# Mixing steps in another order, and eight own-row weight units multiplied in high and low parts

## What was changed

The same weight units and steps are put in another order in `mixing_order`. In the part shown, "GB0.2" now stands before `("DG", 0)`, and "GR1.3" and "GV0.3" at other places between the three GX steps. In `NATIVE_PARTS` the part 1 of SQ, GR, GA and BS is left out, so eight units (two blocks of each of the four) go through the splitting and `own_part` instead of `native_part`.

```diff
@@ -91,25 +91,25 @@
-      ("SP", 0), ("KS", 0), "SQ0.0", "SQ0.1", ("LA", 0), "SQ0.2", "SQ0.3", "SQ1.0", ("LG", 1), ("QT", 0),
...
-      ("ME", 2), ("PR", 3), "GR1.1", ("SC", 4), ("OT", 2), ("GP", 0), ("GP", 1), "GV0.2", ("EX", 4), ("AV", 3),
-      ("GP", 2), ("MM", 3), ("SC", 5), ("PR", 4), ("ME", 3), ("GE", 0), ("GX", 0), ("GX", 1), "GR1.2", "GR1.3",
-      ("OT", 3), ("EX", 5), ("TH", 0), ("AV", 4), "GV0.3", ("GX", 2), ("PS", 0), ("MM", 4), ("ME", 4),
-      ("PR", 5), "GB0.0", "GB0.1", ("DG", 0), ("KT", 0), ("OT", 4), ("LV", 0), ("AV", 5), ("LV", 1), "GV1.0",
-      ("MM", 5), "GB0.2", ("OX", 0), "GB0.3", ("ME", 5), ("LV", 2), ("OQ", 0), ("LV", 3), "GV1.1", "GB1.0",
-      "GB1.1", ("OX", 1), ("MM", 6), ("ME", 6), ("OT", 5), "GB1.2", "GB1.3", "GV1.2", ("MM", 7), "GA0.0",
-      "GA0.1", ("ME", 7), "GV1.3", "GA0.2", ("PS", 1), ("GM", 0), ("OQ", 1), ("OH", 0), "GA0.3", "GA1.0",
-      "GA1.1", ("OX", 2), "GA1.2", "GA1.3", "BS0.0", ("OQ", 2), ("OX", 3), ("TH", 1), "BS0.1", "BS0.2",
...
+      ("KS", 0), "SQ0.0", "SQ0.1", "SQ0.2", "SQ0.3", ("SP", 0), ("LA", 0), ("LG", 1), "SQ1.0", ("QT", 0),
...
+      ("ME", 2), ("PT", 3), ("PR", 3), "GV0.2", ("SC", 4), ("OT", 2), ("GP", 0), ("GP", 1), ("GP", 2), "GR1.1",
+      ("MM", 3), ("ME", 3), ("EX", 4), ("AV", 3), ("GE", 0), ("SC", 5), "GR1.2", ("GX", 0), ("GX", 1), "GV0.3",
+      ("PR", 4), ("PS", 0), "GR1.3", ("GX", 2), ("MM", 4), ("OT", 3), ("EX", 5), ("TH", 0), ("AV", 4),
+      ("ME", 4), "GB0.0", "GB0.1", "GB0.2", ("PR", 5), ("DG", 0), ("KT", 0), ("OT", 4), ("AV", 5), ("LV", 0),
+      ("LV", 1), "GV1.0", ("MM", 5), ("OX", 0), ("ME", 5), "GB0.3", ("LV", 2), "GV1.1", ("OQ", 0), ("LV", 3),
+      ("OX", 1), ("MM", 6), ("OQ", 1), "GB1.0", "GB1.1", "GB1.2", ("ME", 6), "GB1.3", "GV1.2", ("MM", 7),
+      "GA0.0", "GA0.1", ("GM", 0), ("ME", 7), "GV1.3", ("PS", 1), "GA0.2", "GA0.3", ("OX", 2), ("OT", 5),
+      ("OH", 0), ("TH", 1), "GA1.0", "GA1.1", ("OQ", 2), ("OX", 3), ("OQ", 3), ("GN", 0), "GA1.2", "GA1.3",
...
@@ -182,7 +182,7 @@
-NATIVE_PARTS = {"SQ": (1, 3), "GQ": (1, 3), "GR": (1, 3), "GA": (1, 3), "GB": (1, 3), "BS": (1, 3), "BG": (1, 3), "WO": (1, 3), "F2I": (3,)}
+NATIVE_PARTS = {"SQ": (3,), "GQ": (1, 3), "GR": (3,), "GA": (3,), "GB": (1, 3), "BS": (3,), "BG": (1, 3), "WO": (1, 3), "F2I": (3,)}
```

## The computation

```python
h = rmsnorm(x, norm_g)
gq, gk, gv, gr, glr, sq, sk, sv, gate_gla, gate_swa = in_projection(h, w_in)   # D_MODEL = 1024
q, k, v, la = gla_features(gq, gk, gv, glr, w_gate_up, b_gate)
s_gla, o_gla = gla_block(...)            # S_t = diag(alpha_t) S_{t-1} + k_t^T v_t ; o_t = q_t S_t
o_gla = rmsnorm(o_gla, gla_norm_g) * silu(gr)
o_swa, k_keep, v_keep = swa(sq, sk, sv, sinks)   # 16 heads of 64, window 128, softmax with sinks
merged = sigmoid(gate_gla) * (o_gla @ w_br_gla) + sigmoid(gate_swa) * (o_swa @ w_br_swa)
x = x + merged @ w_out
```

## Baseline

| | before |
|---|---|
| median of 3 runs | 701.48 us (699.66 to 758.85) |
| the profiled execution's own time | 701.32 us |
| its span on the slowest core (core 3) | 699.5 us |
| spans of cores 0 to 7 | 698.5, 694.7, 698.5, 699.5, 696.9, 698.7, 696.3, 693.2 us |
| mean granted clock of cores 0 to 7 | 0.990, 0.996, 0.988, 0.990, 0.991, 0.992, 0.991, 0.997 |
| TensorE busy | 687.3 us (98%) |
| VectorE, ScalarE, GpSimd busy | 386.5, 266.7, 227.7 us |
| chain that ended last | TensorE 89%, DMA 5%, VectorE 3% |
| DMA | 114.01 MB, mean 163 GB/s |

### Its profile

The page is one execution under the profiler, slowest core; times in us unless marked ns, Lnnn a source line. Parts: engine busy times, 40 slices in busy tenths (PEclk is TensorE's granted clock), DMA queues, the critical chain, the costliest instruction groups (busy, mean ns, idle before and its releaser), DMA issues.

```text
span 699.5 us, 8148 instructions; the slowest of 8 cores (693.2 to 699.5 us)
## 1 busy us (share of the span) xinstructions
PE 687.3 (98%) x3071; PEld 515.3 (74%) x3071; DVE 386.5 (55%) x575; ACT 266.7 (38%) x372; POOL 227.7 (33%) x100
## 2 busy tenths in 40 slices
PE   9999999999999999999999999999899999999996
PEld 5878888888888888888887866788677555566564
DVE  4668464645546461111122567848731877877896
ACT  4722223222222223222233535546123544655675
POOL 0135444443534444444334462542346000000000
PEclk9999999999999999999999999999699999999999
DMA  8633333333333233333333775533367999999993
GB/s 237 225 121 90 91 104 85 110 87 97 90 91 92 82 97 90 90 107 84 101 92 111 234 204 142 132 94 108 83 184 228 309 322 338 332 328 341 327 328 111
DMA packets 33911, 114.01 MB, mean 163 GB/s; under 512 B 4432, under 2 KB 5168, under 8 KB 33872
## 3 DMA queue, kind: packets, MB, share of 16 engines
q1 hardware_dynamic: 31936, 110.66, 52.1%
q10 hardware_dynamic: 1936, 2.82, 1.3%
HBM read 112.38 MB, written 1.18 MB: 162 GB/s over the span
## 4 chain that ended last, share of the span: by engine, by line
PE 89%; DMA 5%; DVE 3%; ACT 1%; issue 0%; ACTq 0%; DVEq 0%
PE bank L713 86%; DMA raw<-f 5%; PE norm_bank L713 1%; DVE lev L1665 1%; DVE wL L1323 1%; PE bank L816 1%; DVE lev L1664 1%; PE bank L966 1%; ACT lev L1238 0%; PE bank L959 0%; PE bank L1006 0%; ACT wH L1088 0%; PE bank L923 0%; PE bank L1035 0%; ACT fin_row L1187 0%
## 5 line engine op out<-in xcount | busy, mean ns | idle before, releaser
L707 POOL TENSOR_TENSOR wL<-raw,wH 128x1024 fp32r<-128x1024 f32 (+1 forms) x94 | 225.2, 2402 | 310.0 <-ACT wH L1088 310.0
L1088 ACT ACTIVATE wH<-raw 128x1024 fp32r<-128x1024 f32 (+1 forms) x161 | 167.0, 1045 | 193.2 <-PE bank L713 115.8
L713 PE MATMUL bank<-hH,wH 128*128 128x512 f32 (+2 forms) x360 | 141.6, 393 | 0.0
L713 PE MATMUL bank<-hL,wH 128*128 128x512 f32 (+2 forms) x360 | 140.7, 391 | 0.0
L713 PE MATMUL bank<-hH,wL 128*128 128x512 f32 (+1 forms) x352 | 137.6, 391 | 0.0
L1323 DVE TENSOR_TENSOR wL<-raw,wH 128x1024 fp32r<-128x1024 f32 x67 | 80.4, 1223 | 6.9 <-ACT wH L1088 5.7
L713 PE MATMUL bank<-wH,hO 128*96 128x512 f32 x236 | 82.8, 432 | 0.2
L713 PEld LDWEIGHTS bank<-hH,wH 128*128 128x128 f32 (+1 forms) x360 | 67.6, 188 | 16.4 <-issue 0.5
L713 PEld LDWEIGHTS bank<-hL,wH 128*128 128x128 f32 (+1 forms) x360 | 67.7, 188 | 16.4 <-issue 0.5
L713 PEld LDWEIGHTS bank<-hH,wL 128*128 128x128 f32 x352 | 66.4, 189 | 15.4
L713 PE MATMUL bank<-hidH,wH 128*128 128x512 f32 x176 | 69.8, 396 | 0.0
(11 more groups left out here) (275 smaller groups left out, 886.7 us busy)
## 6 DMA issues: line engine op xcount, KB each, us to landing
raw<-mix SPq DMA_DIRECT2D x74, 512.0 KB, 7.5
raw<-f SPq DMA_DIRECT2D x66, 512.0 KB, 19.1
raw<-f1i SPq DMA_DIRECT2D x38, 512.0 KB, 4.4
raw<-f1o SPq DMA_DIRECT2D x16, 448.0 KB, 3.9
raw<-f1o SPq DMA_DIRECT2D x8, 512.0 KB, 4.2
oraw<-open SPq DMA_DIRECT2D x7, 384.0 KB, 8.8
xT<-x SPq DMA_DIRECT2D x8, 256.0 KB, 8.7
tab<-table ACTq DMA_DIRECT2D x1, 674.5 KB, 6.7
```

The costliest lines, as they stand in the source:

```text
L707: pool.tensor_tensor(low[:, 0:n], raw[RAW_SLOT[u][0]][:, 0:n], high[:, 0:n].bitcast(F32), ALU.subtract).then_inc(s_low_pool, 1)
L713: return pe.matmul(out, lhsT, rhs, start=start, stop=stop, skip_group_check=True)
L1088: act.activation(wH[s][:, 0:n], raw[RAW_SLOT[u][0]][:, 0:n], ACT.Copy).then_inc(s_wH, 1)
```

## Timing with the edit

The kernel now needs 0.69% less time.

The kernel after takes 696.82 us in the median (694.01 us at the least) against 701.24 us before, both over 6 runs. The ratio is 0.9931, with a 95% interval of 0.9902 to 0.996: 0.4 to 1.0% faster. The prediction was 693.7 us, in a range of 688 to 700 us, and the measured time lies inside it. On some executions two or more cores run at a lower clock, whatever the kernel; the two medians above hold them, while the ratios and the times of single experiments are given without them, and where every execution was of that kind the spans of cores 0 to 5 are compared instead.

The account below looks back on a forecast made before the run. The prediction took TensorE, busy 98% of the span, to bound the kernel where the change acts. Split units 2.0, wait 2.8 and clock 3.0 summed to 7.8 us, so 693.7 us from 701.48, range 688 to 700 us.

Parts of the forecast that it names:

- The wait: In mixing, TensorE's 3.3 us stop for the decayed keys ahead of DG: most of it goes, 2.8 us gained.
- What makes the wait: In the window of the stop ahead of DG, VectorE is busy 9.15 of 10 us making the decayed keys.
- The clock: Low over two windows after the DG stop (0.69, 0.62); undisturbed worth about 5 us, chance 0.6, counted 3 us.
- The split units: Eight units of queries, GR, GA and BS gain 0.32 us each, 2.6 us in all, of which 2.0 us counted.
- the added rounding and subtraction fall on engines with room: For the eight changed units, the extra work of splitting was held to fit on engines with room; no cost given.
- The last stretch: At the kernel's end, full on DMA and TensorE: starts earlier by what is saved before it.
- The other side: Moved softmax and transpose steps delay VectorE; TensorE waits some 3 us at two or three places, clock drops: 708 us.
- half of four units: GA and BS, near or in the last stretch with DMA share 0.99: only half of their 1.3 us counted.

## Looking back

### Why the direction was right and the gain smaller than predicted

The measured gain is 4.4 us in the medians (701.24 to 696.82 us), the predicted one was 7.8. The main cause of the gain is the new order, and in it one place: less lost to GpSimd running beside VectorE's GX steps, and to the clock of TensorE that fell behind it. With the new order alone, all eight units left in plain fp32, the kernel took 695.5 and 695.7 us; with the eight units split in the old order the ratio was 1.0005 (0.9982 to 1.0027). With three of GpSimd's subtractions cut to 32 of 1024 columns in the old kernel the wait and the fall of the clock went together, and the kernel took 692.8 us.

The sizes of the mechanism come from the stretch between the first mixing step and the first plain fp32 unit of the branch product (BG0.1), in one profiled execution of each kernel, as means of eight cores: before 177.1 us, new order alone 172.4, whole change 171.7, and 169.05 us in the old kernel without the contention.

- **The wait.** The prediction held that most of the 3.3 us ahead of DG would go, 2.8 us. DG's own wait did go, on every core: on core 3 the decayed keys (`kdo`) were begun 1.5 us earlier (492.65 us, not 494.14), and TensorE came to DG 5 us later than it had (496.4 us, not 491.5). But TensorE then waited 1.7 us on the copy of `pts` for AV4, so the gain was 1.6 us. The step that failed is that it weighed only what stands between GX2 and DG. The two operations that GpSimd slows (the next point) now lie in GX1, and the copies of the results of GV0.3 and PR4 out of PSUM queue behind them on VectorE; AV4 needs that of PR4. The same 1.7 us stands in the kernel with the new order alone.
- **What makes the wait.** The prediction saw VectorE busy 9.15 of 10 us in the window of the wait (490 to 500 us) and took it as its load. About 2.8 us of it was not. An operation of 128 x 192 took 0.35 us, and 2.5 to 2.6 us while GpSimd subtracted 128 x 1024; the two slow ones that end in that window took 5.1 us together, instead of 0.7. Three such ones stood in the GX steps before, two after, and none with the subtractions cut, where `kdo` came 6.0 us earlier, counted from the first GX operation. The Trainium skill, SBUF — State Buffer, section "Who interferes with whom", says: "A DVE instruction with two SBUF inputs contends with a GpSimd instruction that reads SBUF". It calls the port pair that the two share an exclusive lock, and lets the order of issue decide who blocks. The trace agrees: the slow operations have two inputs in SBUF, and their 2.5 us is near the 2.4 us of one GpSimd subtraction.
- **The clock.** Given 3.0 us, it is the largest part, and about 3 us came, in part by luck: the 3.0 was a chance of 0.6 of an undisturbed clock worth 5 us, and the clock was not undisturbed. It still fell in one window on seven of eight cores. The two cores that the prediction took as undisturbed before had fallen in one window too (0.83 in 490 to 500 us). Before, the stretch lost 8.0 us against the kernel without contention (177.1 - 169.05), 3.3 of them standing still, so 4.7 us by the clock. With the new order alone it lost 3.3 us, 1.7 of them standing still, so at most 1.6 us by the clock: about 3 us gained. That split lays all that was not standing still on the clock. The clock before stayed low through two windows on six of eight cores (0.61 to 0.68 in 500 to 510 us); after, it was at 1.00 there on all eight.
- **The split units.** Counted at 2.0 us of 2.6. They brought TensorE 0.7 us forward (172.4 to 171.7 us). The price per unit was right: beside the kernel with the new order alone, core 3 passed each of the eight in 0.26 to 0.36 us less, 2.6 us in sum. What failed is "the added rounding and subtraction fall on engines with room": they had room on the average and not at three places. GpSimd's busy time rose from 227.7 to 243.1 us, and TensorE waited 0.4 and 0.2 us for VectorE's results near 437 and 448 us and 0.3 to 0.6 us for the low part of BS0.1. None of the three waits is there with the new order alone. By the starts of the steps on core 3 they cost more than they stand still: the work behind them came 0.6, 0.5 and 0.8 us later, 1.9 us of the 2.6. The 0.7 us that is left is what was measured.
- **The last stretch.** The prediction had it begin earlier by all that is saved before it. It did not pass all of that on. With only half of each weight unit of the second SwiGLU loaded, the kernels before and after differ by 6.2 us (698.9 and 692.7 us), with full loads by 4.4 in the medians and 4.8 by the ratio: the stretch, full on DMA with shares of 0.99 to 1.01, kept 1.4 to 1.8 us by these figures. The direction has a second witness, the size is loose: the interval of the ratio allows 2.8 to 6.9 us, and the mean spans of cores 0 to 5 give 5.1 us with half loads and 4.1 with full ones, so 1.0 us kept. From WO0.1 to the end every core took 115.4 to 115.7 us with half loads; with full ones the mean was 117.4 us before and 118.1 after. On the means of cores 0 to 5 the split units were worth 0.7 us with half loads and 0.1 us with full ones.
- **The other side**, new waits of some 3 us at two or three places and 708 us, did not come: the largest new wait is the one of 1.7 us.

By these terms the sum is 1.6 + 3.1 + 0.7 = 5.4 us to the branch product (177.1 - 171.7), and 4.4 to 4.8 at the end. The clock's 3.1 here is the rest of that difference. That 696.8 us lies inside the range of 688 to 700 us says little for the terms: the wait and the split units were each put at more than came, by 1.2 and 1.3 us, and nothing was taken off for the last stretch beyond half of four units.

### What to carry to other kernels

When an engine looks full ahead of a wait, compare operations of one shape in the timeline before calling it load: a sevenfold longer one beside GpSimd points at contention, and leaving the GpSimd work out shows what it costs. Here that gained 1.3% where reordering around it gained 0.7%; placing that work elsewhere was not tried. A wait of TensorE has a second price in the clock that falls behind it, which can exceed the wait itself (4.7 us behind 3.3 us in the kernel before). And where both TensorE and the DMA are full in the last stretch, count a gain made ahead of it only in part, and test that with smaller loads.

### What the runs showed of the hardware

- A VectorE operation of 128 x 192 with two SBUF inputs took 0.35 us alone and 2.5 to 2.6 us beside a GpSimd subtraction of 128 x 1024, on all eight cores. Beside one of 128 x 32 it took 0.41 us. An operation that began 0.03 us behind the recorded start of GpSimd's was not slowed, the next one, 0.27 us later, was.
- The same wait did not bring the same clock. With the new order alone all eight cores stood still 1.7 us, and six fell to a mean clock of 0.83 in the window behind it while two stayed at 1.00; with the whole change seven fell (0.83 to 0.87) and one stayed. Behind the 3.3 us of before, on six of eight cores the clock was still low in 500 to 510 us, and two had 1.00 again. Matmuls of 256 columns followed each other every 0.12 us at the higher of its two levels and every 0.21 us at the lower (2.4 and 1.2 GHz), and took 0.28 and 0.41 us. In the two kernels with GpSimd's subtractions cut, where this stop was gone, no core left 1.00 between 490 and 520 us.
- A plain fp32 unit leaves a part of its price on its successor. In the kernel after, the plain unit BS0.3 started 1.31 us before the split unit behind it (552.36 to 553.67 us), and that unit took 1.80 us by its starts, where a split unit behind a split one took 1.37 us; its first record was 1.03 us long instead of 0.62. So the price is read over both units: a plain and a split one took 3.1 us together, two split ones 2.8 us.
